# The context norm's sum of squares: eight ones products replaced by GpSimd adds and two products, issued half a unit later

### What is the reference?

```python
def rms_norm(x, g):
    x32 = x.astype(jnp.float32)
    y = x32 * lax.rsqrt(jnp.mean(x32 * x32, axis=-1, keepdims=True) + EPS)
    return (y * g.astype(jnp.float32)).astype(x.dtype)

def modulate(x, g, shift, scale):
    return rms_norm(x, g) * (1.0 + scale) + shift

# first layer
hc = modulate(x_ctx, norm_g[i], shift_c, scale_c)
kc, vc = split_kv(hc @ w_in[:, K0:G0], even_k_norm[e])
```

### What was edited?

The context's squares go side by side, two tiles to a slot, into four slots of 512 columns, with no wait for products between them. GpSimd adds the four slots in three adds between the low halves of unit 2's weights and the low part of unit 3's. Two ones products, over the two halves of the added slot, take the place of eight, and stand behind the first half of unit 2. Two semaphores that guarded loads of tables are merged into one.

```diff
@@ pool_program
         splits(0, 2)
         split_by_halves(2, 0)
+        for a, b in ((4, 5), (6, 7), (4, 6)):
+            pool.wait_ge(sem("csq_ready"), 4 if b == 5 else KT)
+            ins = pool.tensor_tensor(xsq[:, a, :], xsq[:, a, :], xsq[:, b, :], ALU.add)
+            if b == 7:
+                pool.drain()
+        ins.then_inc(sem("csq_added"), 1)
         split(3, 1)
@@ act_program
-        act.dma_start(chan[:, :], nW["chan_dft"]).then_inc(sem("chan_loaded"), 16)
+        act.dma_start(chan[:, :], nW["chan_dft"]).then_inc(sem("tables_loaded"), 16)
...
         for k in range(KT):
-            if k < 4:
+            if k == 0:
                 act.wait_ge(sem("xsq_read"), 4)
-            else:
-                act.wait_ge(sem("csq_read"), k - 3)
-            act.activation(xsq[:, 4 + k % 4, 0:NC], Xc[:, k, :], SQUARE).then_inc(sem("csq_ready"), 1)
+            act.activation(xsq[:, 4 + k // 2, NC * (k % 2):NC * (k % 2) + NC], Xc[:, k, :], SQUARE).then_inc(sem("csq_ready"), 1)
...
         def context_root():
-            act.wait_ge(sem("csq_read"), KT)
+            act.wait_ge(sem("csq_read"), 1)
             act.activation(Rc[:, :], bank(6, NC), SQRT, bias=EPSC, scale=1.0 / D).then_inc(sem("c_root"), 1)
@@ pe_program
-        for k in range(KT):
-            pe.wait_ge(sem("csq_ready"), k + 1)
-            if k == 0:
-                pe.wait_ge(sem("m_copied"), 4)
-            mm(bank(6, NC), ones, xsq[:, 4 + k % 4, 0:NC], start=(k == 0), stop=(k == KT - 1)).then_inc(sem("csq_read"), 1)
-        pe.wait_ge(sem("chan_loaded"), 16)
+        pe.wait_ge(sem("tables_loaded"), 16)
+
+        def context_sum():
+
+            pe.wait_ge(sem("csq_added"), 1)
+            pe.wait_ge(sem("m_copied"), 4)
+            for t in range(2):
+                ins = mm(bank(6, NC), ones, xsq[:, 4, NC * t:NC * t + NC], start=(t == 0), stop=(t == 1))
+            ins.then_inc(sem("csq_read"), 1)
...
         half(2, 0)
+        context_sum()
         chan_dft(0)
         half(2, 1).then_inc(acc_ready, 1)
```

More of the change, by code:

```diff
@@ L1238, in act_program @@
         for lev in range(LEVELS):
-            act.dma_start(mk[lev][:, :], nW["masks"][:, lev * 64:(lev + 1) * 64]).then_inc(sem("mk_loaded"), 16)
+            act.dma_start(mk[lev][:, :], nW["masks"][:, lev * 64:(lev + 1) * 64]).then_inc(sem("tables_loaded"), 16)
         split_next(0, 2, BASE["hg"])
@@ L2039, in y_low @@
             tt(Bl[:, k, :], Yr[:, k, :], Bh[:, k, :].bitcast(F32), ALU.subtract).then_inc(sem("yh_lo"), 1)
-        dve.wait_ge(sem("mk_loaded"), 16 * LEVELS)
+        dve.wait_ge(sem("tables_loaded"), 16 + 16 * LEVELS)
         for h in range(HG_HEADS):
```

### What did one profiled run look like?

One profiled execution on the slowest core, in us unless ns is written; L12 is line 12 of the kernel. 1 busy time (PEld: TensorE's weight loads), 2 busy tenths in 40 slices (PEclk: granted clock), 3 DMA queues, 4 the chain that ended last, 5 costly groups with the idle time before them and its releaser, 6 DMA issues.

```text
span 2745.3 us, 39843 instructions
## 1 busy us (share of the span) xinstructions
PE 2680.3 (98%) x16386; PEld 2203.7 (80%) x16386; DVE 1638.9 (60%) x1815; ACT 1020.4 (37%) x1394; POOL 1010.2 (37%) x612
## 2 busy tenths in 40 slices
PE   8999998999999999999999999999999999999997
PEld 5888778888788888788888888888777888888885
DVE  6496129876944456555546666666869433444436
ACT  5332127763433343444452222222334222222222
POOL 0253115104588864222221111111144754445552
PEclk9999999999999999999999999999999999999998
DMA  7211530022321233111121111111032112121112
GB/s 239 70 31 39 184 123 1 2 78 85 114 62 51 58 108 92 48 45 46 49 58 44 40 40 40 40 39 38 27 92 62 54 39 62 47 62 54 54 31 100
DMA packets 260432, 174.79 MB, mean 64 GB/s; under 512 B 5792, under 2 KB 252960, under 8 KB 259104
## 3 DMA queue, kind: packets, MB, share of 16 engines
q1 hardware_dynamic: 258816, 169.69, 20.5%
q10 hardware_dynamic: 1440, 2.59, 0.3%
HBM read 163.87 MB, written 8.39 MB: 63 GB/s over the span
## 4 chain that ended last, share of the span: by engine, by line
PE 68%; issue 13%; DVE 9%; POOL 4%; ACT 2%; DVEq 2%; SPq 1%; DMA 0%; POOLq 0%; ACTq 0%
PE PS L2637 10%; PE PS L2638 10%; PE PS L2639 10%; PE PS L2209 10%; PE PS L2211 9%; PE PS L2210 9%; POOL Wlo L616 3%; DVE qR L1695 2%; ACT exp L1055 1%; DVE acol L1747 1%; PE PS L2741 1%; PE PS L2748 1%; PE PS L2316 1%; PE PS L2548 1%; PE PS L2826 1%
## 5 line engine op out<-in xcount | busy, mean ns | idle before, releaser
L616 POOL TENSOR_TENSOR Wlo<-Wraw,Whi 128x1024 fp32r<-128x1024 f32 (+1 forms) x140 | 339.4, 2424 | 1018.8 <-ACT Whi L831 1002.4
L2209 PE MATMUL PS<-Bh,Whi 128*128 128x512 f32 x1184 | 472.5, 399 | 6.2 <-DVE Bl L1486 2.8
L2211 PE MATMUL PS<-Bh,Wlo 128*128 128x512 f32 x1184 | 461.8, 390 | 0.0
L2210 PE MATMUL PS<-Bl,Whi 128*128 128x512 f32 x1184 | 461.2, 389 | 0.0
L2209 PE MATMUL PS<-Hh,Whi 128*128 128x512 f32 x672 | 267.2, 398 | 6.8 <-issue 1.7
L2209 PEld LDWEIGHTS PS<-Bh,Whi 128*128 128x128 f32 x1184 | 222.1, 188 | 58.9 <-DVE Bl L1486 6.9
L2211 PE MATMUL PS<-Hh,Wlo 128*128 128x512 f32 x672 | 261.9, 390 | 0.0
L2211 PEld LDWEIGHTS PS<-Bh,Wlo 128*128 128x128 f32 x1184 | 222.2, 188 | 47.5
L2210 PEld LDWEIGHTS PS<-Bl,Whi 128*128 128x128 f32 x1184 | 222.5, 188 | 44.5 <-issue 0.7
L2210 PE MATMUL PS<-Hl,Whi 128*128 128x512 f32 x608 | 236.9, 390 | 0.0
L831 ACT ACTIVATE Whi<-Wraw 128x1024 fp32r<-128x1024 f32 (+1 forms) x140 | 144.4, 1032 | 127.7 <-PE PS L2211 126.5
(11 more groups left out here) (465 smaller groups left out, 5929.1 us busy)
## 6 DMA issues: line engine op xcount, KB each, us to landing
Wraw<-in_w_in SPq DMA_DIRECT2D x64, 512.0 KB, 4.0
adaV<-in_ada_w SPq DMA_DIRECT2D x16, 1024.0 KB, 5.3
Wraw<-in_odd_w_in SPq DMA_DIRECT2D x32, 512.0 KB, 4.9
Wraw<-in_w_up SPq DMA_DIRECT2D x32, 512.0 KB, 4.1
Wraw<-in_w_down SPq DMA_DIRECT2D x28, 512.0 KB, 4.3
Wraw<-in_even_w_in SPq DMA_DIRECT2D x24, 512.0 KB, 3.7
adaW<-in_ada_w SPq DMA_DIRECT2D x8, 1024.0 KB, 11.4
Wraw<-in_even_w_out SPq DMA_DIRECT2D x14, 512.0 KB, 3.8
```

What stands on the lines that cost most here:

```text
L616: pool.tensor_tensor(Wlo[:, slot, 0:tiles, :], Wraw[:, slot, 0:tiles, :], Whi[:, slot, 0:tiles, :].bitcast(F32), ALU.subtract).then_inc(lo ...
L2209: mm(out, Whi[:, u % 2, k, :], hi[:, k, c], start=(k == 0), stop=False)
L2210: mm(out, Whi[:, u % 2, k, :], lo[:, k, c], start=False, stop=False)
L2211: return mm(out, Wlo[:, u % 2, k, :], hi[:, k, c], start=False, stop=(k == KT - 1))
```

### How fast was the old version?

| | |
|---|---|
| time, median of 3 runs | 2750.31 us (2748.93 to 2750.7) |
| profiled execution, span | 2745.3 us |
| PE busy | 2680.3 us (98%) |
| DVE busy | 1638.9 us (60%) |
| ACT busy | 1020.4 us (37%) |
| POOL busy | 1010.2 us (37%) |
| chain that ended last | PE 68%, issue 13%, DVE 9%, POOL 4%, ACT 2% |

### What happened to the run time?

About level: a run takes 0.18% more time than it did.

The changed kernel took 2754.59 us (median of 19 runs, 2753.26 to 2756.29), beside 2749.79 us for the kernel before (19 runs, 2746.38 to 2755.96). The ratio is 1.0018, 95% interval 1.0011 to 1.0025: 4.8 us slower. The profiled execution's span is 2751.4 us.

A forecast was written before the change was run, and what follows sets the result against it. TensorE, 98% busy, was taken to bound the kernel almost everywhere. Its work would come some 2.2 us earlier, most handed back waiting for the fold (74.8 instead of 75.3): 0.6 us gained, 2749.7 us, range 2746.5 to 2752.3.

The forecast's parts named there:

- ScalarE's wait for a free ring slot: On ScalarE around the context's squares: a 2.31 us wait for ring slots, forecast to be removed.
- unit 2's first half forward: On TensorE: unit 2's first half starts at about 67.1 instead of 69.36, some 2.2 us earlier, ending near 72.8.
- The adds were costed at 3.9 us: On GpSimd: three adds of 128x512, 1.29 us each, right behind the low halves, from about 68.1 to 72.0.
- The two products that replace the eight: On TensorE: products shrink from 16 records to 4, about 0.9 us, hardly wait for the adds, end near 73.7.
- the fold would hand back what TensorE gained: Before the channel transform: most of the 2.2 us returns as TensorE's wait for VectorE's fold, leaving 0.6 us gained.
- the setup ends near 68.0 and the adds then lie on the fold: On VectorE: setup steps in front keep the fold from starting much before 68.0; the adds then lie on it.
- The price of one such wait: VectorE's two-operand steps stretch to GpSimd's end: 1.62 us beside one low half, 2.62 us beside a low part.
- The fold "undisturbed, 2.8 us": On VectorE: the fold takes about 2.8 us undisturbed; after the adds it ends near 74.8 instead of 75.3.
- The way to slower: Low halves hold up setup, adds squeeze the fold to near 77, transform 1.5 us late: 2751.8 us; slower by over 0.2%: 0.05.

### Why the prediction missed

Forecast were 2749.7 us, in a range of 2746.5 to 2752.3, and a gain of 0.6 us; measured were 2754.59 against 2749.79, a loss of 4.8 us.

**The main cause.** The three adds on GpSimd hold up VectorE's setup, a chain of tiny steps on 8 columns. The setup stands ahead of the fold, the VectorE steps that prepare unit 0 for TensorE's channel transform. Each setup step that starts beside a running GpSimd operation takes 1.1 to 1.28 us instead of 0.17; the chain grew by 5.05 us, 3.1 of them for the adds. So the fold began at 72.62 us instead of 69.24, and one of its steps then waited 2.1 us for another GpSimd operation, the low part of unit 3's weights. TensorE waited 5.07 us for the fold instead of 0.30, and the transform started 2.40 us late. After that wait it ran at half the clock and took 1.93 us more. With the adds alone taken out (which leaves six of eight tiles out of the sum) the kernel took 2746.33 us; with the adds kept and the setup steps moved behind the folds, 2747.97 us.

The Trainium skill, page SBUF — State Buffer, section SBUF: two separate sides, calls the port pair that VectorE and GpSimd share an exclusive lock: of a GpSimd operation that reads SBUF and a VectorE operation with two inputs there or in a two-port mode, whichever starts first holds the pair for its whole length, and the other is fully blocked. The trace agrees: a two-input step of 8 columns stood for 1.17 us until a GpSimd operation of 1.28 us had ended.

**What held.** Dropping ScalarE's wait for a free ring slot, and the eight products, did bring unit 2's first half forward, by 3.2 us in the traces (forecast 2.2), some 0.45 of which the two executions already differ by ahead of it. The adds were costed at 3.9 us and took 3.97. The two products that replace the eight were costed at 0.9 us, took 1.02, and did not wait for the adds. That the fold would hand back what TensorE gained was the right place to look.

**The step that failed: the setup ends near 68.0 and the adds then lie on the fold.** The setup was taken to keep its old end of 67.94, with the adds on the fold behind it and the fold's work after them, from 72.0. But the same change that moved the low halves of unit 2's weights earlier put them, and the adds behind them, on top of the setup, which ended at 72.54. Five steps that do 0.17 us of work each waited 0.9 to 1.1 us more, two of them for the low halves and three for the adds. Without the adds the chain ran from 62.47 to 69.82, 1.9 us longer than before the change, so the adds account for the other 3.1. The price goes by the GpSimd operations that are met, one held step for each, and not by the size of the step: with the setup moved away, the same three adds cost three large steps of the fold 3.1 us as well. The price of one such wait had been read off the fold's steps and was right; it was applied to the wrong operations. Counted from the context's first square, the fold began 1.1 us later than forecast. That this is so little is luck: the forecast came to 72.0 by letting the whole fold stand behind the adds, and with the setup moved away the fold ran step by step between them (66.66 to 73.63).

**The fold "undisturbed, 2.8 us".** It took 5.16 us from its first step to the transform, 2.4 more than forecast; in the sum this is the largest error. Unit 3's low part fell on the fold at 74.32, and one step took 2.56 us in place of 0.42. The late start brought the fold there: with the adds taken out, and all else as in the changed kernel, the fold was over at 72.83 and the low part started at 74.73. Before the change a fold step met the same low part (2.62 us), which was already part of the 6.14 us from the fold's start to the transform; the forecast counted it out.

**The clock was no term of the sum.** The forecast had a wait for the fold, but every product behind it at full speed. After 5.07 us of standing still the granted clock was 0.50, and the transform took 4.22 us instead of 2.29. With ten products put into the wait, their result unused, it took 2.30 us at 1.00. The Trainium skill, page TensorE: Matmul & The Clock Gate, Part 1, describes two levels of the clock, the lower one after idleness. The windows show both, 1.00 ahead of the wait and 0.50 behind it. The three errors, 1.1, 2.4 and 1.9 us, make 5.4 us, the distance from the 0.6 us gained that were forecast to the 4.8 us lost.

**The way to slower** was named rightly in kind (setup steps held up, the fold squeezed), but only the low halves were charged to the setup, and the adds, not unit 3's low part, were to squeeze the fold; that made it 1.5 us. With the adds charged to the setup as well, and the clock, it is the measured outcome; slower by over 0.2% had been given a chance of 0.05, and the measured 0.18% lies just inside the class of within 0.2%.

### What carries over to other kernels?

Before giving GpSimd new work, list what VectorE has queued at that moment after the change, not before it: each GpSimd operation can hold one VectorE step for nearly its whole length, however tiny the step (1.0 us more for 0.17 us of work here), and a chain passes every such wait on to what stands behind it. Such a chain, if its results are needed late, belongs behind the urgent work (6.6 us here). A gain ahead of a join is worth nothing until the other arm of the join is shown to come earlier too, and a new wait of several microseconds on TensorE should be priced with the slower products behind it (1.9 us here, behind 5.07 us).

### What did the runs show of the hardware?

Where VectorE and GpSimd both have work queued they take turns: beside the second low half and the three adds one setup step was held for each GpSimd operation (the held steps start at 65.94, 67.18, 68.44 and 69.77 us). GpSimd pays too, 4.87 us for three adds beside the fold's steps of up to 513 columns against 3.97 beside steps of 8 columns. The wait is booked as busy time of the operation that waits, not as idle time: the five held setup steps make 5.0 of the 8.3 us by which the page showed more VectorE work in the same 1815 instructions.
